# Hybrid decoder block on eight cores: attention results transposed by DMAs, the mixers' norm summed on GpSimd, the merge buffer kept by chunk

## The chip, the cores and the metric

One Trainium2 chip, eight cores. Each core computes one of the eight batch rows (2048 positions, 1024 channels) with the same program; the cores exchange nothing. The time is that of the slowest core, in device microseconds (us). Lower is better.

## The reference

One decoder layer. `h` is the RMS-normed input; three token mixers read it, their results are gated and summed, and two feed-forward nets (FFN) stand around them.

```python
x = x + 0.5 * swiglu_ffn(rms_norm(x, g_ffn1), w_ffn1_in, w_ffn1_out)      # d_ff 2816
h = rms_norm(x, g_mix)
rq, rk, rv, rg, dq, dk, dv, mq, gates = split(h @ w_in)                   # width 13312
ret = retention(rq, rk, rv, positions)            # 4 heads, dk 256, dv 512, chunks of 128
ret = rms_norm(ret) * silu(rg)
dif = diff_attention(rms(dq), rms(dk), dv, lam)   # 8 heads, 2 maps of 64, values 128, causal
#     softmax(q0 k0) - lam * softmax(q1 k1), then @ v
dif = rms_norm(dif, g_diff_out) * (1 - lam_init)
mo  = memory_attention(rms(mq), rms(mk), mv)      # 256 memory tokens, 4 heads of 256
y = sig(gt0)*(ret @ w_br_ret) + sig(gt1)*(dif @ w_br_diff) + sig(gt2)*(mo @ w_br_mem)
x = x + y @ w_o
x = x + 0.5 * swiglu_ffn(rms_norm(x, g_ffn2), w_ffn2_in, w_ffn2_out)
```

## The kernel before

Activations lie transposed in SBUF (channels on partitions), in four tiles `t` of 512 positions. Weights come in blocks of 1 MB through four buffers `wbuf`, loaded by GpSimd's DMA queue in a fixed plan; `W.give` frees a buffer and issues the next load of the plan.

The stages, in time order: first FFN (`ffn("f1")`), the mixers' norm per tile at its end (`after1`, `norm` with `done = ("mix", t)`), retention (`r_proj` projects, `r_core` and `r_tail` compute; 16 units `u = h*4 + t`), its merge (`merge("mr")`), memory attention and its merge, differential attention (`d_proj`, `d_score`, `d_out`, `d_tail`), its merge (`merge("md")`), the output projection `wo` with the second FFN's norms, and the second FFN.

What sets the order of instructions: every piece of work is a generator that yields operations, and `Sched.run` (line 277) plays them against a table of costs. It always emits the operation with the earliest start by these costs, and on a tie the one of higher priority. So an operation's place in its engine's queue is where the costs say that its inputs are ready. Costs that matter here: a 512-column matmul is n/2400 + 0.003 us, an operation on GpSimd 0.2 + n/500 us (line 619), each with 0.06 us for the semaphore. At run time each engine works through its queue strictly in order.

`norm` (line 690) squares eight 128x512 pieces of x on ScalarE, VectorE and GpSimd into three bf16 tiles `nsq`, and adds over channels by eight TensorE matmuls with a constant matrix of 1/1024, one per piece; then ScalarE takes Ln and Exp, and VectorE writes `hT`.

`d_tail` (line 1452) finishes one head and tile: VectorE copies the sums out of PSUM, forms the difference and its sum of squares, scales into the bf16 tile `dn` (two buffers), TensorE transposes the four 128x128 blocks into a PSUM bank (of `d_main`, banks 6 and 7, which the projections use too), and VectorE multiplies that by `gdo`, one value per partition, into `DIF`.

`r_tail` (line 1004) ends a retention chunk with `flip` (line 637), a DMA that transposes 128x512 bf16, issued by SyncE. The four chunks of a head and tile share one dependency record (`RTb[t * 4 + h]`), and a chunk's blocks land 512 columns apart in `RT`.

All operations of a kind have one line, that of their helper: 597 `mm`, 601 `tp` (transpose by TensorE), 608 ScalarE, 612 `stt`, 620 `tt`, 625 `ts` and 631 `cp` on VectorE (620 on GpSimd too), 639 `flip`.

Of the kernel before, what the change touches and what calls it, by code (L numbers as in the profile page):

```python
# [371 lines left out]
def build_program():  # L372
    nc = bass.Bass("TRN2", target_bir_lowering=False)
    es = ExitStack()
    with es:
# [313 lines left out]

        def norm(xap, xb, t, gcol, done):  # L690
            yield ms_pool.free
            m = ms_pool.get()
            for k in range(KC):
                yield nsq_s.free
                i = nsq_s.get()
                e = (("act", "dve") * 4 if done[0] == "f1" else ("act", "dve", "pool", "act", "pool", "act", "dve", "pool"))[k]
                if e == "act":
                    yield act(nsq[i][:, :], xap(k), AF.Square, [xb(k)], [nsqb[i]], TT)
                else:
                    yield tt(nsq[i][:, :], xap(k), xap(k), ALU.mult, [xb(k)], [nsqb[i]], TT, eng=e)  # L700
# [1010 lines left out]
```

How the kernel before makes its waits and increments, by code:

```python
    def emit(self, op):  # L187
# [18 lines left out]
            ids = self.dma_sem_ids[eng]  # L206
            sid = ids[self.dma_rr[eng] % NDMA_SEM]
            self.dma_rr[eng] += 1
            if self.count[sid] > 0:
                deps.append((sid, self.count[sid]))
        need = [tok for tok in deps if self._need(eng, tok)]
        fused = None
        if need and op.fuse and eng in ("act", "dve"):
            fused = need.pop()
        for tok in need:
            self.engs[eng].wait_ge(self.sems[tok[0]], tok[1])
        ins = op.fn(self.engs[eng])
        if fused is not None:
            ins._wait_ge(self.sems[fused[0]], fused[1])
        if op.dma is not None:
            ins.then_inc(self.sems[sid], 16)
            self.count[sid] += 16
            tok = (sid, self.count[sid])
            self.snap[tok] = list(self.clk[eng])
# [26 lines left out]
    def drain(self, toks):  # L251
        for tok in toks:
            if self._need("sp", tok):
                self.engs["sp"].wait_ge(self.sems[tok[0]], tok[1])
# [117 lines left out]
def build_program():  # L372
# [1212 lines left out]
                yield W.load([dep])  # L1585
        sch.spawn(load_consts(), 5)
        sch.spawn(w_start(), 5)
        sch.spawn(main(), 10)
        sch.run()
        P.drain([outb.last_w] + list(outb.readers))
        for q in ("sp",):
            for sid in P.dma_sem_ids[q]:
                if P.count[sid] > 0 and P.clk["sp"][sid] < P.count[sid]:
                    nc.sync.wait_ge(P.sems[sid], P.count[sid])
        build_program.stats = (dict(P.t), dict(P.busy))
    return nc
```

## Time and profile before

| | |
|---|---|
| time, median of 3 runs | 2416.55 us (2415.44 to 2417.32) |
| profiled execution: its own time / span of the slowest core | 2416.2 / 2415.1 us |
| spans of the eight cores | 2411.1 to 2415.1 us |
| TensorE (PE) busy | 2345.1 us, 97%, 13568 matmuls |
| VectorE (DVE) busy | 1248.6 us, 52% |
| ScalarE (ACT) busy | 962.3 us, 40% |
| GpSimd (POOL) busy | 140.7 us, 6% |
| chain that ended last | PE 91%, ACT 3%, DVE 3%, DMA 1%, issue 1% |

```profile
## 2 busy tenths in 40 slices
PE   6999999999999999999999999999999999999998
DVE  5577334485555562112444576777754655344334
ACT  3111110247766764134631487788861121101110
POOL 1000000110000000000000111111100110000000
PEclk9999999999999999999999999999999999999999
```

The span is cut into 40 slices of 60.4 us; a digit is the busy share in tenths. TensorE is at 90% or more in all but the first and the last slice. ScalarE is near full only in slices 24 to 29, the differential attention. A matmul's duration in the profile is longer than the distance between two matmuls that follow each other, since they overlap; what a matmul costs is read from start to start.

### The profile page before, as it was taken

The page shows a single profiled execution, that of the slowest core. Times are in us where ns is not written, and L with a number is a line of the kernel's source. Part 1 is how long each engine was busy: PE and PEld are TensorE (multiplying, and loading weights), DVE is VectorE, ACT ScalarE, POOL GpSimd, SP SyncE. Part 2 cuts the span into 40 slices and gives each one's busy share as a digit, 9 for nine tenths or more (in the row PEclk, how much of TensorE's full clock was granted, in tenths as well). Part 3 has the DMA queues.
Part 4 walks back from the last instruction along what each step waited for, and adds up shares of the span by engine and source line. Part 5 has one row for each costly group of instructions (what it writes and reads, how often), then busy time and mean ns, then how long its engine had stood idle before and what let it go on. Part 6 is the DMA issues. An engine that isn't in the chain of part 4 may idle for free.

```text
span 2415.1 us, 34622 instructions; the slowest of 8 cores (2411.1 to 2415.1 us)
## 1 busy us (share of the span) xinstructions
PE 2345.1 (97%) x13568; PEld 1131.1 (47%) x13568; DVE 1248.6 (52%) x2411; ACT 962.3 (40%) x1647; POOL 140.7 (6%) x173
## 2 busy tenths in 40 slices
PE   6999999999999999999999999999999999999998
PEld 2444444444444444454444465565554444444443
DVE  5577334485555562112444576777754655344334
ACT  3111110247766764134631487788861121101110
POOL 1000000110000000000000111111100110000000
PEclk9999999999999999999999999999999999999999
DMA  8231321342332414242012200200205322211203
GB/s 233 39 58 24 52 41 30 100 110 37 63 56 39 73 25 79 49 74 53 18 18 44 45 2 2 48 7 2 36 2 139 70 44 35 53 35 19 52 18 139
DMA packets 52109, 124.56 MB, mean 52 GB/s; under 512 B 36976, under 2 KB 37232, under 8 KB 40688
## 3 DMA queue, kind: packets, MB, share of 16 engines
q0 software_dynamic: 10512, 75.50, 18.2%
q1 hardware_dynamic: 41440, 46.84, 6.7%
q8 instruction: 114, 1.87, 0.3%
q14 instruction: 43, 0.35, 0.1%
HBM read 172.66 MB, written 16.78 MB: 78 GB/s over the span
## 4 chain that ended last, share of the span: by engine, by line
PE 91%; ACT 3%; DVE 3%; DMA 1%; issue 1%; SPq 0%; DVEq 0%; ACTq 0%; POOLq 0%
PE pw L597 91%; ACT ET L608 2%; DMA wbuf<-w_in 1%; PE pw L601 1%; ACT nrs L608 1%; DMA xT<-x 0%; DVE dU L612 0%; DVE qraw L631 0%; DVE drc L612 0%; DVE dn L612 0%; DVE dU L631 0%; ACT L608 0%; DVE hT L612 0%; DVE mqn L612 0%; ACT nsq L608 0%
## 5 line engine op out<-in xcount | busy, mean ns | idle before, releaser
L597 PE MATMUL pw<-hT,wbuf 128*128 128x512 bf16 x4864 | 1170.3, 381 | 13.2 <-DVE hT L612 4.4
L597 PEld LDWEIGHTS pw<-hT,wbuf 128*128 128x128 bf16 x4864 | 470.9, 98 | 549.0 <-issue 30.0
L608 ACT ACTIVATE sgf<-pw 128x512 f32<-128x512 f32 x176 | 104.2, 596 | 703.7 <-PE pw L597 703.7
L597 PE MATMUL pw<-uu,wbuf 128*128 128x512 bf16 x1408 | 334.4, 379 | 0.0
L597 PE MATMUL pw<-wbuf,hT 128*128 128x512 bf16 x1280 | 305.7, 379 | 1.1 <-DMA wbuf<-w_in 1.1
L608 ACT ACTIVATE ET<-pw 128x1024 bf16<-128x1024 f32 (+1 forms) x288 | 265.8, 973 | 64.3 <-PE pw L597 62.7
L620 DVE TENSOR_TENSOR uu<-pw,sgf 128x512 bf16<-128x512 f32 x176 | 120.9, 690 | 277.6 <-PE pw L597 277.3
L597 PEld LDWEIGHTS pw<-uu,wbuf 128*128 128x128 bf16 x1408 | 137.8, 98 | 165.9
L597 PEld LDWEIGHTS pw<-wbuf,hT 128*128 128x128 bf16 x1280 | 122.6, 98 | 136.0 <-issue 3.6
L597 PE MATMUL pw<-Vd,ET 128*128 128x129 bf16 x2176 | 174.1, 220 | 7.4 <-ACT ET L608 4.2
L612 DVE SCALAR_TENSOR_TENSOR xT<-pw,xT 128x512 f32<-128x512 f32 x192 | 130.7, 689 | 75.7 <-PE pw L597 71.9
L597 PEld LDWEIGHTS pw<-Vd,ET 128*128 128x128 bf16 x2176 | 135.0, 98 | 63.2 <-issue 50.7
L597 PE MATMUL pw<-RT,wbuf 128*128 128x512 bf16 x512 | 118.5, 382 | 0.1
L608 ACT ACTIVATE gsm<-pw 128x512 f32<-128x512 f32 x64 | 38.1, 597 | 185.9 <-PE pw L597 185.8
L597 PE MATMUL pw<-nsq,cbf_sb 128*128 128x512 bf16 (+1 forms) x208 | 72.7, 380 | 24.5 <-DMA cbf_sb<-cbf 9.4
L597 PE MATMUL pw<-dq,dk 64*128 64x256 bf16 (+1 forms) x1152 | 85.3, 265 | 7.6 <-ACT ET L608 5.8
L612 DVE SCALAR_TENSOR_TENSOR x2l<-pw,x2l 128x512 f32<-128x512 f32 x96 | 65.6, 690 | 51.0 <-PE pw L597 49.0
L608 ACT ACTIVATE nrs<-pw,epsc 128x512 f32<-128x512 f32 (+1 forms) x97 | 65.6, 677 | 64.9 <-PE pw L597 64.0
L612 DVE SCALAR_TENSOR_TENSOR x2h<-pw,x2h 128x512 f32<-128x512 f32 x96 | 65.6, 690 | 47.8 <-PE pw L597 46.0
L620 DVE TENSOR_TENSOR Ysum<-pw,gsm 128x512 bf16<-128x512 f32 x32 | 22.1, 691 | 131.5 <-PE pw L597 128.8
L620 DVE TENSOR_TENSOR sgR<-pw,sgt 128x512 bf16<-128x512 f32 x64 | 44.2, 690 | 81.8 <-ACT sgt L608 81.6
L620 POOL TENSOR_TENSOR nsq<-qraw 128x512 bf16<-128x512 f32 x64 | 67.8, 1061 | 290.0 <-DVE qraw L631 222.1
(125 smaller groups left out, 2197.6 us busy)
## 6 DMA issues: line engine op xcount, KB each, us to landing
wbuf<-w_in POOLq DMA_DIRECT2D x26, 1024.0 KB, 10.6
wbuf<-w_ffn_in POOLq DMA_DIRECT2D x21, 1024.0 KB, 10.1
wbuf<-w_ffn_out POOLq DMA_DIRECT2D x10, 1024.0 KB, 9.5
xs<-xT SPq DMA_DIRECT2D x4, 2048.0 KB, 14.2
xT<-x SPq DMA_DIRECT2D x6, 1024.0 KB, 23.5
wbuf<-w_br_ret POOLq DMA_DIRECT2D x4, 1024.0 KB, 10.0
wbuf<-w_mem_kv POOLq DMA_DIRECT2D x4, 1024.0 KB, 11.1
x2l<-xs SPq DMA_DIRECT2D x2, 2048.0 KB, 15.1
```

The source lines that it names most:

```text
L597: return Op("pe", lambda e: e.matmul(out, lhsT=lhsT, rhs=rhs, start=start, stop=stop, **kw), reads, writes, n / 2400.0 + 0.003, 0.17, sign ...
L601: return Op("pe", lambda e: e.transpose(out, in_, identb), reads + [b_cbf], writes, 0.062, 0.17, signal=sig)
L608: return Op("act", lambda e: e.activation(out=out, in_=in_, func=func, **kw), reads, writes, c, 0.08, fuse=("accum_out" not in kw), tab=TA ...
L612: return Op("dve", lambda e: e.scalar_tensor_tensor(out=out, in0=in0, scalar=scalar, in1=in1, op0=op0, op1=op1, **kw), reads, writes, 0.16 ...
L620: return Op(eng, lambda e: e.tensor_tensor(out=out, in0=in0, in1=in1, op=op), reads, writes, c)
```

## The change

It has five parts.

1. The mixers' norm (`done[0] == "mix"`): ScalarE squares all eight pieces in f32 (`acc`, then `sqf`, two buffers), GpSimd adds six of them into `acc`, VectorE adds the last into a bf16 `nsq`, and one matmul takes the place of eight. The two f32 tile pairs lie behind the FFN's tiles, where retention's tiles come later.
2. The attention result: `d_tail` multiplies by the row's scale and by `gdo` (now 128 columns wide, the same on all partitions) in one VectorE operation, and a transposing DMA (`flip`) writes `DIF`. The TensorE transposes, their PSUM bank and the VectorE multiply out of PSUM are gone.
3. `RT` is laid out by chunk: a flip writes 512 adjacent columns under a record of its own, and the merge matmul reads its 512 columns as four runs of 128.
4. The means' factors move from constant matrices into the Ln's `scale`, so `cbf` has 512 columns instead of 768. The second FFN's norms square on ScalarE (six) and VectorE (two) instead of ScalarE (three), VectorE (two) and GpSimd (three).
5. In differential attention the buffer of `("dk", 0)` is given back after head 5 instead of head 3, so that two loads are not issued at once.

```diff
-CB_ID, CB_O1024, CB_BD64, CB_O256, CB_ONE, CB_TRI, CB_N = 0, 128, 256, 384, 512, 640, 768
+CB_ID, CB_BD64, CB_ONE, CB_TRI, CB_N = 0, 128, 256, 384, 512
...
-            RT, RTb = L.one("RT", NT * 16 * TT, BF16, NT * 4)
+            RT, RTb = L.one("RT", NT * 16 * TT, BF16, NT * 16)
...
+            acc, accb = L.many("acc", 2, TT, F32)
+            sqf, sqfb = L.many("sqf", 2, TT, F32)
...
         def norm(xap, xb, t, gcol, done):
...
-                e = (("act", "dve") * 4 if done[0] == "f1" else ("act", "dve", "pool", "act", "pool", "act", "dve", "pool"))[k]
...
-                yield mm(bk(m), ones_d, nsq[i][:, :], k == 0, k == KC - 1, [nsqb[i], b_cbf], [bkb[m]], TT, sig=True)
+            if done[0] != "mix":
...
+                    e = (("act", "dve") * 4 if done[0] == "f1" else ("act", "dve", "act", "act", "act", "act", "dve", "act"))[k]
...
+            else:
+                yield acc_s.free
+                a = acc_s.get()
+                yield act(acc[a][:, :], xap(0), AF.Square, [xb(0)], [accb[a]], TT)
+                for k in range(1, KC):
+                    yield sqf_s.free
+                    i = sqf_s.get()
+                    yield act(sqf[i][:, :], xap(k), AF.Square, [xb(k)], [sqfb[i]], TT)
+                    if k < KC - 1:
+                        yield tt(acc[a][:, :], acc[a][:, :], sqf[i][:, :], ALU.add, [accb[a], sqfb[i]], [accb[a]], TT,
+                                 eng="pool")
+                        sqf_s.put(i)
...
+                yield tt(nsq[n][:, :], acc[a][:, :], sqf[i][:, :], ALU.add, [accb[a], sqfb[i]], [nsqb[n]], TT)
...
+                yield mm(bk(m), ones1, nsq[n][:, :], True, True, [nsqb[n], b_cbf], [bkb[m]], TT, sig=True)
...
-            yield act(nrs[j][:, :], bk(m), AF.Ln, [bkb[m], b_eps], [nrsb[j]], TT, bias=epsc[:, 0:1])
+            yield act(nrs[j][:, :], bk(m), AF.Ln, [bkb[m], b_eps], [nrsb[j]], TT, bias=epsc[:, 0:1],
+                      scale=1.0 / 1024.0)
...
-            o3 = RT[:, (t * 16 + h * 4) * TT:(t * 16 + h * 4 + 4) * TT].rearrange("p (a b) -> p a b", a=4)
-            yield flip(o3[:, :, c * 128:(c + 1) * 128], rets[i][:, :], [retsb[i]], [RTb[t * 4 + h]], 131072)
+            o = (t * 16 + h * 4 + c) * TT
+            yield flip(RT[:, o:o + TT].rearrange("p (e q) -> p e q", e=4), rets[i][:, :], [retsb[i]],
+                       [RTb[t * 16 + h * 4 + c]], 131072)
...
-                    W.give(("dk", g))
                     W.give(("dq", g))
+                if h in (5, 7):
+                    W.give(("dk", h // 6))
...
             for i in range(4):
-                yield ts(dn[j][:, i * 128:(i + 1) * 128], r4[:, i, 0:128], s4[:, i:i + 1], None, ALU.mult, None,
-                         [rawb[i], sb_], [dnb[j]], 128, True)
+                yield stt(dn[j][:, i * 128:(i + 1) * 128], r4[:, i, 0:128], s4[:, i:i + 1], gdo[:, :], ALU.mult, ALU.mult,
+                          [rawb[i], sb_, b_gdo], [dnb[j]], 180)
             dO_s.put(tile)
-            yield d_main.free
-            b = d_main.get()
-            pb = bk(b).bitcast(BF16)
-            for i in range(4):
-                yield tp(pb[:, i * 128:(i + 1) * 128], dn[j][:, i * 128:(i + 1) * 128], [dnb[j]], [bkb[b]], i == 3)
+            o3 = DIF[:, (t * 8 + h) * TT:(t * 8 + h + 1) * TT].rearrange("p (a b) -> p a b", a=4)
+            yield flip(o3, dn[j][:, :], [dnb[j]], [DIFb[t * 8 + h]], 131072)
             dn_s.put(j)
-            yield ts(DIF[:, (t * 8 + h) * TT:(t * 8 + h + 1) * TT], pb[:, 0:512], gdo[:, 0:1], None, ALU.mult, None,
-                     [bkb[b], b_gdo], [DIFb[t * 8 + h]], TT)
-            d_main.put(b)
...
+        def r_src(t, k):
+            o = t * 16 + k // 4 * 4
+            r5 = RT[:, o * TT:(o + 4) * TT].rearrange("p (c e q) -> p c e q", c=4, e=4)
+            return r5[:, :, k % 4, :], RTb[o:o + 4]
```

The change moves instructions. TensorE's queue in the attention, around the first finished tile, before (`dq,dk` scores, `Vd,ET` sums with the values, `hT,wbuf` projections, `cbf_sb,dn` the transposes, `nsq,cbf_sb` the q/k norms):

```order
L597 MATMUL pw<-Vd,ET 128x129 x6
L597 MATMUL pw<-hT,wbuf 128x512
L601 MATMUL pw<-cbf_sb,dn 128x128 x4
L597 MATMUL pw<-Vd,ET 128x129 x8
L597 MATMUL pw<-hT,wbuf 128x512 x2
L597 MATMUL pw<-dq,dk 128x256 x8
```

The same place of the changed kernel:

```order
L597 MATMUL pw<-Vd,ET 128x129 x6
L597 MATMUL pw<-hT,wbuf 128x512 x5
L597 MATMUL pw<-Vd,ET 128x129 x8
L597 MATMUL pw<-hT,wbuf 128x512 x2
L597 MATMUL pw<-dq,dk 128x256 x8
```

The four transposes are gone, and projection matmuls stand where they stood; the scores and value sums keep their order.

TensorE's queue at the start of retention's first unit, before (`qr,kr` the unit's scores, `vR,sD` and `vR,kT` a chunk's output and state, `stbf,qr` the use of the state, `wbuf,hT` projections of the next unit):

```order
L597 MATMUL pw<-wbuf,hT 128x512 x8
L597 MATMUL pw<-qr,kr 128x128 x8
L597 MATMUL pw<-vR,sD 128x512
L597 MATMUL pw<-vR,kT 128x512 x2
L597 MATMUL pw<-stbf,qr 128x512 x2
L597 MATMUL pw<-vR,sD 128x512
L597 MATMUL pw<-vR,kT 128x512 x2
L597 MATMUL pw<-stbf,qr 128x512 x2
```

The same place of the changed kernel:

```order
L597 MATMUL pw<-qr,kr 128x128 x8
L597 MATMUL pw<-wbuf,hT 128x512 x5
L597 MATMUL pw<-vR,sD 128x512
L597 MATMUL pw<-vR,kT 128x512 x2
L597 MATMUL pw<-wbuf,hT 128x512 x4
L597 MATMUL pw<-stbf,qr 128x512
L597 MATMUL pw<-wbuf,hT 128x512
L597 MATMUL pw<-stbf,qr 128x512
L597 MATMUL pw<-vR,sD 128x512
L597 MATMUL pw<-vR,kT 128x512 x2
L597 MATMUL pw<-wbuf,hT 128x512 x5
L597 MATMUL pw<-stbf,qr 128x512 x2
```

Fifteen projection matmuls (5, 4, 1 and 5) now stand between the unit's steps, where before all of them came ahead of it.

## Rows read from the trace of the kernel before

**Rows 1.** Windows: stretch, busy us (x count) PE, PEld, DVE, ACT, POOL; clock, DMA, GB/s
```profile
454.00:500.00 46.00, 46.00 (x214) 20.61 (x212) 35.68 (x53) 15.24 (x21) 6.99 (x8) 1.00 0.38 115
...
1353.00:1800.00 447.00, 422.58 (x4517) 257.51 (x4516) 310.17 (x955) 353.17 (x487) 70.03 (x69) 1.00 0.08 15
```

**Rows 2.** Waits of TensorE, whole span: releaser, us in total, times, longest
```profile
PE pw L597 <- ACT ET L608: 10.0, 29, 0.8
PE pw L597 <- DMA cbf_sb<-cbf: 9.4, 1, 9.4
...
PE pw L597 <- DVE DIF L625: 1.2, 3, 0.7
...
PE pw L601 <- DVE dn L625: 0.9, 1, 0.9
...
PE pw L601 <- DVE qraw L631: 0.5, 2, 0.2
```

**Rows 3.** Timeline of TensorE, end of the first FFN: start, us, operation, count
```profile
511.01 10.09 PE L597 MATMUL pw<-wbuf,hT 128*128 128x512 bf16 x46
520.93 0.59 PE L597 MATMUL pw<-nsq,cbf_sb 128*128 128x512 bf16 x2
```

**Rows 4.** Timeline of TensorE around one group of transposes
```profile
1489.22 0.39 PE L601 MATMUL pw<-cbf_sb,dn 128*128 128x128 bf16 x4
1489.44 0.38 PE L597 MATMUL pw<-hT,wbuf 128*128 128x512 bf16 x1
```

**Rows 5.** Instructions by tile: count, duration ns min/median/max, first and last start
```profile
L612 DVE SCALAR_TENSOR_TENSOR dU<-dU,drc x128: 333/348/1212, 1370.0 to 1794.0; 128x128 f32<-128x128 f32 x128
L612 DVE SCALAR_TENSOR_TENSOR dn<-dU x128: 274/286/294, 1370.5 to 1796.0; 128x128 bf16<-128x128 f32 x128
...
L625 DVE TENSOR_SCALAR dn<-dU,dss x128: 269/285/1273, 1374.8 to 1800.9; 128x128 bf16<-128x128 f32 x128
...
L597 PE MATMUL pw<-DIF,wbuf x256: 379/379/379, 1787.9 to 1884.9; 128*128 128x512 bf16 x128
L625 DVE TENSOR_SCALAR DIF<-pw,gdo_sb x32: 471/483/485, 1378.4 to 1802.1; 128x512 bf16<-128x512 bf16 x32
```

**Rows 6.** Tile rets, retention's transposing DMAs: issue to landing
```profile
DMA to landing us min/median/max: 2.4/2.4/16.6
```

**Rows 7.** Timeline of TensorE, retention's first unit; idle time ahead in brackets
```profile
546.88 0.38 PE L597 MATMUL pw<-vR,sD 128*128 128x512 bf16 x1 [0.94 <-DVE sD L620]
...
548.25 0.86 PE L597 MATMUL pw<-stbf,qr 128*128 128x512 bf16 x2 [0.56 <-ACT stbf L608]
...
551.29 0.59 PE L597 MATMUL pw<-stbf,qr 128*128 128x512 bf16 x2 [1.53 <-DVE rets L612]
...
553.21 1.01 PE L597 MATMUL pw<-stbf,qr 128*128 128x512 bf16 x2 [0.68 <-DVE rets L612]
```

**Rows 8.** Windows, the ten microseconds behind it
```profile
550.00:555.00 5.00, 3.03 (x10) 1.13 (x11) 1.50 (x2) 4.16 (x12) 0.00 (x0) 0.80 0.13 26
555.00:560.00 5.00, 5.00 (x34) 2.72 (x33) 3.20 (x7) 2.52 (x7) 0.00 (x0) 0.86 0.26 52
```

**Rows 9.** Tiles nsq and hT: durations ns min/median/max
```profile
L620 POOL TENSOR_TENSOR nsq<-qraw x64: 1030/1039/1548, 1352.5 to 1729.4; 128x512 bf16<-128x512 f32 x64
...
L608 ACT ACTIVATE nsq<-xT x28: 612/629/632, 8.2 to 522.1; 128x512 bf16<-128x512 f32 x28
...
L620 DVE TENSOR_TENSOR nsq<-x2h x4: 672/1264/1859, 1931.5 to 1949.7; 128x512 bf16<-128x512 f32 x4
...
L612 DVE SCALAR_TENSOR_TENSOR hT<-xT,pvec_sb,nrs x64: 737/743/1657, 17.8 to 541.1; 128x512 bf16<-128x512 f32 x64
```

**Rows 10.** Waits of TensorE, 1880 to 2010 us (output projection)
```profile
PE pw L597 <- DVE nsq L620: 0.8, 1, 0.8
```

**Rows 11.** DMA issues: line, queue, count, KB each, us to landing
```profile
cbf_sb<-cbf SPq DMA_DIRECT2D x1, 192.0 KB, 7.7
```

**Rows 12.** Windows, DMA share and GB/s at the start
```profile
10.00:20.00 10.00, 4.33 (x11) 0.98 (x10) 4.25 (x6) 3.21 (x5) 2.83 (x4) 1.00 1.01 338
```

More of the change, by code:

```diff
@@ L688, in build_program @@
         ms_pool = pool_of(7)
+        acc_s, sqf_s = Slots(range(2)), Slots(range(2))
         def norm(xap, xb, t, gcol, done):
-            yield ms_pool.free
-            m = ms_pool.get()
-            for k in range(KC):
-                yield nsq_s.free
-                i = nsq_s.get()
-                e = (("act", "dve") * 4 if done[0] == "f1" else ("act", "dve", "pool", "act", "pool", "act", "dve", "pool"))[k]
[L697 to L700, printed above, removed]
-                yield mm(bk(m), ones_d, nsq[i][:, :], k == 0, k == KC - 1, [nsqb[i], b_cbf], [bkb[m]], TT, sig=True)
-                nsq_s.put(i)
+            if done[0] != "mix":
+                yield ms_pool.free
+                m = ms_pool.get()
+                for k in range(KC):
+                    yield nsq_s.free
+                    i = nsq_s.get()
+                    e = (("act", "dve") * 4 if done[0] == "f1" else ("act", "dve", "act", "act", "act", "act", "dve", "act"))[k]
+                    if e == "act":
+                        yield act(nsq[i][:, :], xap(k), AF.Square, [xb(k)], [nsqb[i]], TT)
+                    else:
+                        yield tt(nsq[i][:, :], xap(k), xap(k), ALU.mult, [xb(k)], [nsqb[i]], TT)
+                    yield mm(bk(m), ones1, nsq[i][:, :], k == 0, k == KC - 1, [nsqb[i], b_cbf], [bkb[m]], TT, sig=True)
+                    nsq_s.put(i)
+            else:
+                yield acc_s.free
[9 more added lines that the diff above has]
+                        sqf_s.put(i)
+                yield nsq_s.free
+                n = nsq_s.get()
+                yield tt(nsq[n][:, :], acc[a][:, :], sqf[i][:, :], ALU.add, [accb[a], sqfb[i]], [nsqb[n]], TT)
+                sqf_s.put(i)
+                acc_s.put(a)
+                yield ms_pool.free
+                m = ms_pool.get()
+                yield mm(bk(m), ones1, nsq[n][:, :], True, True, [nsqb[n], b_cbf], [bkb[m]], TT, sig=True)
+                nsq_s.put(n)
@@ L1124, in merge @@
                             ap, b_ = src(t, k)
-                            yield mm(bk(z), wt[:, o:o + 128], ap, k == 0, k == nk - 1, [wb, b_], [bkb[z]], TT)
+                            b_ = b_ if isinstance(b_, list) else [b_]
+                            yield mm(bk(z), wt[:, o:o + 128], ap, k == 0, k == nk - 1, [wb] + b_, [bkb[z]], TT)
                         sch.spawn(ev(z, g, t, c), 1)
@@ L1148, in m_kv @@
                 yield act(nsq[i][:, c256], mk, AF.Square, [memTb], [nsqb[i]], 256)
-                yield mm(bk(m)[:, c256], ones_d, nsq[i][:, c256], k == 0, k == KC - 1, [nsqb[i], b_cbf], [bkb[m]], 256,
+                yield mm(bk(m)[:, c256], ones1, nsq[i][:, c256], k == 0, k == KC - 1, [nsqb[i], b_cbf], [bkb[m]], 256,
                          sig=True)
@@ L1181, in m_kv @@
                         yield act(nsq[i][:, c256], bk(bks[dc])[:, c256], AF.Square, [bkb[bks[dc]]], [nsqb[i]], 256)
[L1182 removed]
+                        yield mm(bk(m)[:, c256], ones1, nsq[i][:, c256], dc == 0, dc == 1, [nsqb[i], b_cbf], [bkb[m]],
                                  256, sig=True)
@@ L1217, in m_core @@
                 yield act(nsq[i][:, :], bk(bks[dc]), AF.Square, [bkb[bks[dc]]], [nsqb[i]], TT)
-                yield mm(bk(m), ones256, nsq[i][:, :], dc == 0, dc == 1, [nsqb[i], b_cbf], [bkb[m]], TT, sig=True)
+                yield mm(bk(m), ones1, nsq[i][:, :], dc == 0, dc == 1, [nsqb[i], b_cbf], [bkb[m]], TT, sig=True)
                 nsq_s.put(i)
@@ L1542, in main @@
             sch.spawn(m_first(), 4)
-            yield from merge("mr", lambda t, k: (RT[:, (t * 16 + k) * TT:(t * 16 + k + 1) * TT], RTb[t * 4 + k // 4]), 16, 4, 0,
+            yield from merge("mr", r_src, 16, 4, 0,
                              g_banks, lambda t: (lambda: all(("rt", 12 + t, c) in flags for c in range(4))))
@@ L1608, in _consts @@
     cbf[:, CB_ID:CB_ID + 128] = np.eye(128)
-    cbf[:, CB_O1024:CB_O1024 + 128] = 1.0 / 1024.0
     cbf[0:64, CB_BD64:CB_BD64 + 64] = 1.0 / 64.0
     cbf[64:128, CB_BD64 + 64:CB_BD64 + 128] = 1.0 / 64.0
-    cbf[:, CB_O256:CB_O256 + 128] = 1.0 / 256.0
     cbf[:, CB_ONE:CB_ONE + 128] = 1.0
```

17 lines of the change are left out of this document (8 added, 9 removed).

## The prediction

> **What bounds the kernel now.** I read the table of 40 slices first: TensorE is at nine tenths or more from the second slice to the last but one, and the granted clock is full nearly throughout. The kernel is bound by TensorE's queue, and an edit is worth what it takes out of that queue, or out of the idle time in it. Next the windows by stage. At the end of the first FFN, where the mixers' norm runs, TensorE has no idle time at all: 46.00 of 46 us [rows 1]. In differential attention it is busy 422.6 of 447 us, with ScalarE beside it at 353.2 [rows 1]; only there could another engine take over. Then TensorE's waits: the longest is for ScalarE's exponentials, 10.0 us in 29 pieces of at most 0.8, the next 9.4 us for the constants at the start [rows 2]. Last the timeline, since a matmul's listed duration overlaps the next: from start to start 46 matmuls of 512 columns take 520.93 - 511.01 = 9.92 us, so one costs 0.216 us [rows 3].
>
> **Mixers' norm.** Four norms with eight matmuls each become four with one: 28 fewer, 28 x 0.216 = 6.0 us, out of a stretch in which TensorE never idles, so all of it counts. What takes their place is off TensorE: 5 more squares per norm on ScalarE, 4 x 5 x 0.63 = 12.6 us [rows 9] where it is busy 15.2 of 46 us [rows 1], and 24 adds on GpSimd. But the one matmul now stands behind a serial chain (squares, six adds, VectorE's add), in the place where the planner's costs put it, and every matmul behind it waits if the chain is late. The planner takes 0.2 + 512/500 + 0.06 = 1.28 us per add. No row shows an add of two f32 tiles; the nearest, GpSimd's product of 512 columns, has a median of 1.04 us and at most 1.55 [rows 9]. At 1.04 the chain is early and nothing waits. At 1.55 each norm is 6 x (1.55 - 1.28) = 1.6 us late, 6.5 us for four. I take +0.5, near the median.
>
> Here a row speaks against the change. VectorE's write of `hT`, with two SBUF inputs, takes 0.743 us in the median and up to 1.657, its `dU` operation 0.348 and up to 1.212, GpSimd's product 1.039 and up to 1.548 [rows 5, 9]: each is sometimes held for about the length of one operation of the other. The Trainium skill (SBUF — State Buffer, its section on what contends) says that a VectorE instruction with two SBUF inputs and a GpSimd instruction that reads SBUF share one read interface, and that the later one fully blocks. By that rule the chain of adds stretches where `hT` of the tile before is written next to it, and the time goes towards the late end above; the maxima of these rows agree with it. I weigh it as a rival below.
>
> **Attention results.** Out of TensorE's queue go 32 groups of four transposes; the group at 1489.22 is followed at 1489.44, so 32 x 0.22 = 7.0 us [rows 4]. With them go the waits that belong to them: for the bank that VectorE's `DIF` operation held 1.2 us, for `dn` 0.9 and for `qraw` 0.5, 2.6 in all [rows 2]. Some of it will be spent waiting for ScalarE instead; I take half, 1.3. On the other side ScalarE is at 79% of this stage (353.2 of 447), and a queue that gets denser waits more often for the exponentials: I take 1.0 off. That makes -7.3; the bounds are 0 (ScalarE sets the pace) and -9.6.
>
> VectorE: 128 scalings of 0.285 us become 128 operations with two SBUF inputs. Nearest rows are 0.286 (one tile read twice) and 0.348 (`dU`) [rows 5]; with the second that is +8.1 us. 32 x 0.483 = 15.5 us of `DIF` go [rows 5]. VectorE gets 7.4 us lighter, at 310 of 447 us.
>
> SyncE gets 32 flips. In retention a flip lands after 2.4 us in the median and 16.6 at worst [rows 6]. Two things wait for it. First, `dn` has two buffers: the tile after next is at least 10 of the 288 score pairs later, at 447/288 = 1.55 us each 15.5 us, and the VectorE operation that refills `dn` would hold VectorE's queue if the flip took longer. Second, the merge: its first matmul starts at 1787.9 and the last `DIF` is written at 1802.1 [rows 5]; the matmuls of the last tile stand behind 3 x 48 x 0.216 = 31 us of others, so they start at about 1819, and even the worst landing comes in time. Both cost nothing. SyncE's queue holds nothing else there until the reloads of x, which follow the merge's first half.
>
> **Start of retention.** The order of TensorE's queue changes here. Before, all projections that could run stand ahead of the first unit, and its serial chain leaves TensorE idle 0.94 + 0.56 + 1.53 + 0.68 = 3.7 us [rows 7]. Behind that idle time the granted clock is 0.80 and 0.86 in two windows of 5 us, that is, part of the time at the lower of the two levels (1.2 of 2.4 GHz): 0.20 x 5 + 0.14 x 5 = 1.7 us [rows 8]. Now 15 projection matmuls, 3.2 us, stand between the unit's steps. Bounds: 0 (the chain is as long as before and the wait moves to the steps without filler) and -5.4. I take -3.0, most of the filler and little of the clock. At retention's end the queue is as before.
>
> **The merge's reads.** 512 matmuls read `RT` as four runs of 128 columns. No row shows such a read. Nothing gained is one bound; the other is four matmuls of 128 columns in its place, 0.22 against 0.216 us [rows 3, 4], 512 x 0.004 = 2 us, and with the readings' rounding 3. I take 0, since the number of columns is the same. The flips' separate records free SyncE only: TensorE has no wait on `RT` in its list.
>
> **The rest.** The second FFN's norms lose GpSimd: VectorE's squares there take 1.264 us in the median and up to 1.859 beside it [rows 9], and TensorE waited 0.8 us for one [rows 10]; -0.5, bounds 0 and -1. `cbf` is 64 KB shorter: the start moves 338 GB/s [rows 12], so 0.2 us; the bounds are 0 and, by its own landing, 7.7/3 = 2.6 us [rows 11]. I take -0.2. The later return of `("dk", 0)` delays loads whose readers are heads away: 0.
>
> **Sum.** -6.0 + 0.5 - 7.3 - 3.0 - 0.5 - 0.2 = -16.5 us. From the profiled execution's 2416.2 (span 2415.1; the median of the runs is 2416.55) that gives 2399.7: I predict 2400 us. The terms' own bounds make 2393 to 2407.
>
> **Rivals.**
> (a) ScalarE paces the attention and the transposes were hidden. For it: 353 of 447 us busy, and its exponentials are TensorE's first releaser. Against: TensorE's share is 95%, ScalarE's 79%. Time: 2416.2 - 9.2 = 2407.0.
> (b) The waits go too: the rest of the 2.6 us (1.3), all of the 5.4 us at retention's start (2.4 more), and half of the 10.0 us for the exponentials as VectorE and the PSUM banks get freer (5.0). For it: a bank fewer is asked of a pool of two. Against: exponentials are not made faster. 2399.7 - 8.7 = 2391.
> (c) The norm's matmuls come late, by the contention above, 1.55 us per add, and the merge's reads cost 3: 2399.7 + 6.0 + 3 = 2408.7.
> (d) The other side, slower: an add of two different f32 tiles on GpSimd takes about twice what the product of one tile takes, or more. ScalarE's queue is paced by it too, since `sqf` has two buffers and the FFN's gates wait behind the squares. From 1.28 us per add TensorE waits 24 x (add - 1.28); the gain is gone at 1.28 + 17/24 = 2.0 us, and at 2.4 us the time is 2399.2 + 26.9 = 2426. For it: six adds in series without slack in the plan. Against: the product reads both its inputs as well, and takes 1.04.
>
> **Chances.** Forecast 0.57, (a) 0.20, (b) 0.11, (c) 0.08, (d) 0.04. The measurement tells about 0.2%, 5 us, from no change: faster means below 2411.7. The forecast, (b) and (a) lie below by 4 us and more, (c) by 3: faster 0.91, same 0.05, slower 0.04. The range, 2390 to 2411, holds (a) to (c); outside are (d) and the far ends.
>
> **What would show it.** TensorE's queue at the end of the first FFN: four lone `nsq` matmuls with no idle time ahead of them; GpSimd's `acc` adds at about 1.04 us, below 1.28. Attention: the stage from the first score to the last about 7 us shorter, busy share of TensorE still near 95%, waits for ScalarE not above 13 us, `dn` operations near 0.35 us, flips landing in 2 to 3 us. Retention's first unit: idle time of 1 us or less in place of 3.7 and a granted clock above 0.9 in the windows behind it. The matmuls on `RT` still 0.216 apart. I would be wrong if the attention kept its length with longer waits for `ET` (a), or if idle time stood ahead of the lone norm matmuls (c, d).

## The result

The changed kernel takes 2409.3 us in the median, the kernel before in the same rounds 2417.0: ratio 0.9967 (95% interval 0.9956 to 0.9978), 0.33% faster. That is 7.8 us by the medians and 8.0 by the ratio, of the 16.5 forecast; the time lies inside the range, and near the prediction's cases (a) and (c) rather than its forecast. Neither (a) nor (c) is the cause, so that the range holds it is luck. Some executions of any version (three of nine here, one of nine before) are longer by some per cent, at a lower granted clock on half of the cores, and all ratios leave them out.

Where versions that ran on different occasions are compared below, it is by their ratios to the kernel before of the same rounds; 0.1% is 2.4 us.

### The profile page after: what moved, and what is told of

It is laid out like the page before. It is cut to its first block, busy times and chain, and to the rows that moved or that the text cites. A ratio compares the mean times of both kernels' runs of the same rounds, so it can differ in the third digit from the quotient of the medians.

```text
span 2408.9 us, 34080 instructions; the slowest of 8 cores (2395.6 to 2408.9 us)
## 1 busy us (share of the span) xinstructions
PE 2319.3 (96%) x13160; PEld 1122.9 (47%) x13412; DVE 1240.9 (52%) x2375; ACT 976.0 (41%) x1679; POOL 149.4 (6%) x173
## 4 chain that ended last, share of the span: by engine, by line
PE 88%; ACT 5%; DVE 2%; DMA 2%; POOL 1%; issue 1%; SPq 0%; POOLq 0%; DVEq 0%; ACTq 0%
PE pw L597 88%; ACT ET L608 3%; POOL acc L620 1%; DMA RT<-rets 1%; ACT nrs L608 1%; DMA wbuf<-w_in 0%; DMA xT<-x 0%; PE pw L601 0%; ACT stbf L608 0%; ACT L608 0%; DVE dn L612 0%; DVE dU L631 0%; DVE mqn L612 0%; ACT sqf L608 0%; DVE qraw L631 0%
## 5 line engine op out<-in xcount | busy, mean ns | idle before, releaser
L597 PE MATMUL pw<-hT,wbuf 128*128 128x512 bf16 x4727 | 1153.8, 382 | 25.4 <-DVE Tm L620 10.4
L597 PE MATMUL pw<-wbuf,hT 128*128 128x512 bf16 x1235 | 300.3, 379 | 2.9 <-DMA wbuf<-w_in 0.5
L597 PE MATMUL pw<-Vd,ET 128*128 128x129 bf16 x2176 | 173.6, 220 | 11.3 <-ACT ET L608 5.2
L612 DVE SCALAR_TENSOR_TENSOR rets<-pw,ssq,sgR 128x512 bf16<-128x512 f32 x64 | 47.8, 747 | 70.8 <-ACT ssq L608 60.5
```

The source lines that it names most:

```text
L597: return Op("pe", lambda e: e.matmul(out, lhsT=lhsT, rhs=rhs, start=start, stop=stop, **kw), reads, writes, n / 2400.0 + 0.003, 0.17, sign ...
L612: return Op("dve", lambda e: e.scalar_tensor_tensor(out=out, in0=in0, scalar=scalar, in1=in1, op0=op0, op1=op1, **kw), reads, writes, 0.16 ...
```

## The profile after

The profiled execution took 2409.9 us, on its slowest core, 6. The list of cores (span, mean granted clock) comes first. Before, they lay within 4 us of each other (2411.1 to 2415.1); now they lie 13.3 us apart.

```profile
core 1: 2395.6 us, clock 0.996
...
core 6: 2408.9 us, clock 0.993
```

Cutting the span where tensors first enter TensorE's queue shows where this comes from (us, read from the first matmul of each kind in the trace by tile):

| from ... to | before, core 1 | after, core 1 | after, core 6 |
|---|---|---|---|
| first `uu` matmul to first projection | 435.0 | 431.4 | 431.5 |
| to first `vR,sD` | 43.1 | 40.0 | 40.0 |
| to first merge matmul on `RT` (retention) | 382.3 | 384.0 | **398.9** |
| to first `dq,dk` | 429.8 | 428.7 | 428.6 |
| to first `DIF` matmul (attention) | 428.8 | 420.7 | 419.5 |
| to first `Ysum` matmul | 97.2 | 97.0 | 96.8 |
| to the end | 529.9 | 526.5 | 526.4 |

Every stage is equal or shorter but one: retention takes 384.0 to 398.9 us over the eight cores, where it took 379.3 to 382.3. What TensorE waits for, whole span, core 6, answers to [rows 2] (its trace holds 13160 of 13412 matmul records, so a little of this idle time is not real):

```profile
PE pw L597 <- ACT ET L608: 10.7, 34, 0.8
PE pw L597 <- DVE Tm L620: 10.4, 3, 5.6
...
PE pw L597 <- DMA cbf_sb<-cbf: 7.2, 1, 7.2
...
PE pw L597 <- DVE nsq L620: 1.9, 5, 0.5
```

The second line is new in its size, with single waits of up to 5.6 us; in retention these add up to 2.5 to 9.7 us by core. VectorE's timeline there shows what holds `Tm` up, which is not work on `Tm` (start, us, operation, idle time ahead and its releaser):

```profile
610.74 0.68 DVE L620 TENSOR_TENSOR Tm<-pw,cosT 128x512 f32<-128x512 f32 x1
617.26 0.75 DVE L612 SCALAR_TENSOR_TENSOR rets<-pw,ssq,sgR 128x512 bf16<-128x512 f32 x1 [5.84 <-DMA RT<-rets]
617.93 1.28 DVE L620 TENSOR_TENSOR Tm<-pw,sinT 128x512 f32<-128x512 f32 x2
```

`rets` has two buffers. This is the fourth `rets` of its unit, and it waits until the flip that reads its buffer is done. The chain of waits at the same place names that flip, 11.28 us long, and GpSimd's queue in the same microseconds shows two 1 MB loads issued just behind its start:

```profile
605.95 11.28 DMA RT<-rets
617.24 0.02 issue
617.26 0.75 DVE rets L612
618.01 0.61 DVE Tm L620
```

```profile
606.19 0.53 POOL L352 DMA_DIRECT2D wbuf<-w_in  x1 [13.70 <-PE pw L597]
607.91 0.53 POOL L352 DMA_DIRECT2D wbuf<-w_in  x1 [1.19 <-PE pw L597]
```

TensorE then waits, and starts again at the lower clock (timeline, then windows with the granted clock as the third number from the end):

```profile
618.76 5.28 PE L597 MATMUL pw<-hT,wbuf 128*128 128x512 bf16 x12 [5.57 <-DVE Tm L620]
```

```profile
615.00:620.00 5.00, 1.24 (x4) 0.44 (x5) 2.74 (x5) 0.00 (x0) 0.00 (x0) 0.78 1.03 167
620.00:625.00 5.00, 4.78 (x16) 1.93 (x16) 2.38 (x4) 0.00 (x0) 0.00 (x0) 0.54 0.81 148
```

Twelve matmuls take 5.28 us instead of 12 x 0.216 = 2.6. The same comes again at 833.75 (4.15 us of wait, then 14 matmuls in 6.08 us instead of 3.0). So the two waits, 9.7 us, cost about 5.7 more in clock, 15.4 in all. The run p_after below, with the same queues and without these waits, takes 383.2 us for retention on core 6 instead of 398.9, 15.7 less. Per core the waits of `rets` for a flip sum to 3.1 us on core 1, 4.0 to 4.7 on cores 3, 4 and 7, 7.6 and 7.7 on 5 and 0, 9.5 on 2 and 10.3 on 6, in the order of the spans but for one pair. Before, they were 0 on all cores but one, which had 0.2.

Why did the kernel before not wait? Its flips were as slow (16.6 us at worst [rows 6]). But on its core 6 the fourth `rets` of the same unit starts at 628.51, behind a dozen other VectorE operations, where its buffer has long been free:

```profile
628.51 0.74 DVE L612 SCALAR_TENSOR_TENSOR rets<-pw,ssq,sgR 128x512 bf16<-128x512 f32 x1
```

The other steps, on core 6. The norm at the end of the first FFN, [rows 3]: the lone matmul, with idle time ahead in three cases of four, and the GpSimd adds and VectorE's last add behind it ([rows 9]):

```profile
465.08 0.38 PE L597 MATMUL pw<-nsq,cbf_sb 128*128 128x512 bf16 x1 [0.45 <-DVE nsq L620]
...
482.18 0.38 PE L597 MATMUL pw<-nsq,cbf_sb 128*128 128x512 bf16 x1 [0.32 <-DVE nsq L620]
```

```profile
L620 POOL TENSOR_TENSOR acc<-acc,sqf x24: 1264/1378/1802, 455.9 to 507.8; 128x512 f32<-128x512 f32 x24
...
L620 DVE TENSOR_TENSOR nsq<-acc,sqf x4: 682/692/1748, 464.2 to 509.4; 128x512 bf16<-128x512 f32 x4
```

Retention's first unit, [rows 7, 8]: idle 1.21 + 1.93 = 3.1 us instead of 3.7, and on core 6 the clock behind it hardly better:

```profile
543.83 0.59 PE L597 MATMUL pw<-stbf,qr 128*128 128x512 bf16 x2 [1.21 <-DVE rets L612]
...
547.00 1.01 PE L597 MATMUL pw<-stbf,qr 128*128 128x512 bf16 x2 [1.93 <-DVE rets L612]
```

```profile
550.00:555.00 5.00, 5.00 (x21) 2.11 (x20) 2.10 (x6) 1.25 (x4) 0.00 (x0) 0.71 0.13 25
555.00:560.00 5.00, 4.95 (x30) 2.50 (x29) 4.40 (x8) 0.75 (x2) 0.00 (x0) 1.00 0.13 26
```

That differs by core, and not by the wait. The same 3.1 us stand on all eight cores, but from 540 to 565 us the granted clock is 0.86 on four of them, 0.93 on one and 1.00 on three: 3.4, 1.7 and 0 us lost. Before it was 0.93 on all eight. The run oldrt below shows what it costs, core 0 and then core 6 in the same execution (retention 381.6 and 378.3 us):

```profile
540.00:565.00 25.00, 21.85 (x100) 9.75 (x100) 11.68 (x21) 15.54 (x39) 0.00 (x0) 0.86 0.11 22
```

```profile
540.00:565.00 25.00, 21.86 (x113) 10.19 (x112) 14.71 (x25) 18.38 (x46) 0.00 (x0) 1.00 0.16 28
```

Attention and merge, [rows 5, 6]: the new `dn` operation, the flips' landing, and the merge's matmuls on `RT`, each 379 ns as those on `DIF` were before:

```profile
L612 DVE SCALAR_TENSOR_TENSOR dn<-dU,dss,gdo_sb x128: 335/351/1037, 1381.9 to 1799.6; 128x128 bf16<-128x128 f32 x128
...
DMA to landing us min/median/max: 2.4/2.4/10.8
```

```profile
L597 PE MATMUL pw<-RT,wbuf x512: 379/379/379, 937.5 to 1116.9; 128*128 128x512 bf16 x171
```

## The experiments

Theory: the loss is part 3's records. A record is what the planner keeps for a tile: who wrote it last and when. The four chunks of a head and tile used to share one, so the planner, which takes a flip to wait for the flip before it under the same record, believed that `rets` buffers came free late, and placed the fourth `rets` far down VectorE's queue. With a record per flip it places it as soon as its own price of a flip allows (0.5 + 0.66 + 2.0 = 3.2 us by its table), and there the real flip, which took 6.8 to 11.3 us in the two places where `rets` waited on each core, is not back. Rivals: the layout by chunk (strided runs slow the flip or the merge); the norm (retention starts from another state of the queues); the loads as such. The forecast's own step had a price of zero for all of part 3.

**rets3**: the changed kernel with a third `rets` buffer.

```
+            r2, r2b = L.many("rets1", 1, TT, BF16)
+            rets, retsb = rets + r2, retsb + r2b
-        Tm_s, rets_s, sgt_s = Slots(range(5)), Slots(range(2)), Slots(range(2))
+        Tm_s, rets_s, sgt_s = Slots(range(5)), Slots(range(3)), Slots(range(2))
```

> The changed kernel with a third buffer `rets`. Theory A (in the changed kernel VectorE's queue is held in retention by a flip whose `rets` buffer it needs, 3.1 to 10.3 us a core, and TensorE runs dry behind it): VectorE has no wait for `RT<-rets`, TensorE no wait for `Tm` above 1 us, all eight spans lie within 4 us of each other, time 2396 us (2393 to 2399), ratio to the kernel before 0.9915. Rival B (the norm's adds at 1.28 us and more, and the order of retention that they bring, cost the time): the flip waits go, but the time stays at 2405 to 2410.

Measured: 2399.8 us, ratio 0.994 (0.9926 to 0.9954), cores 2394.2 to 2398.7. No `rets` waits for a flip. On core 6 the fourth one stands at the same place as in the changed kernel, behind the first `Tm` operation, and goes without a wait, 6.2 us behind the second:

```profile
605.90 0.75 DVE L614 SCALAR_TENSOR_TENSOR rets<-pw,ssq,sgR 128x512 bf16<-128x512 f32 x1 [1.38 <-ACT ssq L610]
610.24 0.75 DVE L614 SCALAR_TENSOR_TENSOR rets<-pw,ssq,sgR 128x512 bf16<-128x512 f32 x1 [3.00 <-ACT ssq L610]
612.11 0.74 DVE L614 SCALAR_TENSOR_TENSOR rets<-pw,ssq,sgR 128x512 bf16<-128x512 f32 x1
```

That is 9.5 us below the changed kernel by the medians, 0.27% or 6.5 us by the two ratios to the kernel before, and a little above the range expected. Retention still takes 385.1 to 386.8 us, more than before. TensorE has a wait of 3.1 us for `sgR` there on every core, up to 2.7 for `kT` and up to 2.3 for weights. A third buffer changes the planner's order in other places too, so why this is left stays open.

**oldrt**: the changed kernel with part 3 taken back, layout and records.

```
-            RT, RTb = L.one("RT", NT * 16 * TT, BF16, NT * 16)
+            RT, RTb = L.one("RT", NT * 16 * TT, BF16, NT * 4)
-            yield flip(RT[:, o:o + TT].rearrange("p (e q) -> p e q", e=4), rets[i][:, :], [retsb[i]],
-                       [RTb[t * 16 + h * 4 + c]], 131072)
+            yield flip(o3[:, :, c * 128:(c + 1) * 128], rets[i][:, :], [retsb[i]], [RTb[t * 4 + h]], 131072)
```

> The changed kernel with `RT` laid out and recorded as before (one record for a head's four chunks, merge reads adjacent columns). Theory A1 (the separate records let the planner put the fourth `rets` of a unit early, ahead of a flip that is slow): the waits of VectorE for `RT<-rets` are under 1 us, time 2396 to 2400. Theory A2 (the waits come from the phase in which weight loads meet the flips, which the norm's part moved): waits of 3 to 10 us stay, time 2405 to 2410.

Measured: 2397.4 us, ratio 0.9926 (0.9912 to 0.994). Retention takes 378.3 to 381.7 us and no `rets` waits for a flip. SyncE's queue waits for its own flips again (52.3 us on core 1), as in the kernel before. Part 3 in the changed kernel costs 0.41%, 10 us, by the ratios (11.9 by the medians, but the kernel before was 1.8 us faster in these rounds); without it the change makes 0.74% instead of 0.33%. This version beats both kernels. The layout is not what makes flips slow: they land after 2.4 us in the median and 13.7 to 16.8 at worst here, 15.2 to 17.0 before, and 13.7 to 15.8 in the changed kernel.

**late**: the changed kernel, with the buffers of `rv` and `rg` given back (and so the next loads issued) only behind the unit's last flip.

```
-                        W.give(("rv", h))
-                        W.give(("rg", h))
+                        sch.spawn(r_give(u, h), 3)
```

`r_give`, left out here, waits for the flag of the unit's fourth flip and then gives both back.

> The changed kernel with the buffers of the value and gate weights given back (and so the next loads issued) only after the unit's last flip is issued. Theory A: no flip of those units has a load beside it, VectorE's waits for flips are under 2 us, time 2394 to 2401, provided that the later loads are still in time (a wait of TensorE for `wbuf` under 1 us). Rival B: 2405 to 2410, the waits for flips no part of it.

Measured: 2452.2 us, ratio 1.0154 (1.014 to 1.0168). The expectation failed. On core 2 the loads go out at 607.77 and 609.49, and `rets` waits longer than ever (waits between 540 and 945 us):

```profile
DVE rets L612 <- DMA RT<-rets: 25.5, 3, 11.1
PE pw L597 <- DVE Tm L620: 20.4, 3, 8.7
```

What the planner moves by a few microseconds only lets loads and flips meet elsewhere. The run says that the wait for a flip can cost far more than it does in the changed kernel; it does not tell the theories apart.

**nomix**: the changed kernel with all norms as before.

```
-            if done[0] != "mix":
+            if True:
-                    e = (... ("act", "dve", "act", "act", "act", "act", "dve", "act"))[k]
+                    e = (... ("act", "dve", "pool", "act", "pool", "act", "dve", "pool"))[k]
```

> The changed kernel with all norms as before (squares on three engines, eight matmuls, GpSimd in the second FFN's norms too). Theory A1 (records): the waits for flips stay, 28 matmuls come back, time 2411 to 2416. Theory A2 (phase, moved by the norm): the waits go, time 2400 to 2405. The norm's own gain by my prediction is 5.5 us.

Measured: 2411.6 us, ratio 0.9984 (0.9974 to 0.9994). The waits for flips stay (4.0 to 11.3 us per core, the most on core 2), so the norm does not bring them in:

```profile
DVE rets L612 <- DMA RT<-rets: 11.3, 2, 6.3
```

The norms, those of the second FFN among them, are worth only 0.17%, 4 us, in this comparison, in which both kernels carry the waits; p_mix below has the mixers' norm without them.

The next runs replace every transposing DMA by a plain copy of the same 128 KB, in the same order and queue, which separates placing from the flip's own time:

```
-            return Op("sp", lambda e: e.dma_start(out=out, in_=in_, transpose=True), reads, writes, 0.35,
+            src = in_.rearrange("p (e q) -> p e q", e=4)
+            return Op("sp", lambda e: e.dma_start(out=out, in_=src), reads, writes, 0.35,
```

**p_before**: the kernel before with plain copies.

> The kernel before with its 64 flips as plain copies (transposition left out). Every flip was waited for by nothing but SyncE's own queue, so all theories expect no change: within 0.1% of the kernel before, 2413 to 2418, and SyncE's own wait for its flips, 61 us, mostly gone. If it is faster by more than 2.4 us, the flips cost something in the kernel before that no wait shows.

Measured: 2415.7 us, ratio 0.9999 (0.9988 to 1.0009). As expected in time; but SyncE's own wait for its copies, core 1, is nearly what its wait for flips was (60.9 us, 12.2 at most, in the kernel before): that part of the expectation failed. A plain copy is held up as well, for up to 15.0 us here.

```profile
SPq L216 <- DMA RT<-rets: 52.9, 19, 10.7
```

**p_after**: the changed kernel with plain copies.

> The changed kernel with all 96 flips as plain copies of the same 128 KB by the same queue, in the same order: the data of retention and attention stay untransposed, so this part of the computation is left out. Theory 1 (a rets waits for the flip of the tile in its buffer, and the flip is slow because it is a transposing DMA that meets loads): a plain copy lands in 2 to 4 us in nearly all cases, the waits of VectorE's rets for it vanish (under 1 us), time 2395 to 2400. Rival (any SyncE transfer beside a 1 MB load is held up for 10 us): landings of 10 us and more stay, the waits stay at 3 to 10 us, and the time at 2405 to 2411.

Measured: 2396.8 us, ratio 0.9922 (0.9908 to 0.9936), 0.45% or 11 us below the changed kernel by the ratios. No `rets` waits for a copy on any core. The queues of TensorE, VectorE and ScalarE through retention are those of the changed kernel, operation by operation, and the fourth `rets` goes at once, while copies still land after up to 13.9 us on core 6 (tile `RT`), which theory 1 did not expect:

```profile
610.37 0.75 DVE L612 SCALAR_TENSOR_TENSOR rets<-pw,ssq,sgR 128x512 bf16<-128x512 f32 x1 [3.00 <-ACT ssq L608]
612.23 0.74 DVE L612 SCALAR_TENSOR_TENSOR rets<-pw,ssq,sgR 128x512 bf16<-128x512 f32 x1
```

```profile
L640 SPq DMA_DIRECT2D RT<-rets x64: 464/465/529, 544.7 to 938.1; - x64
...
DMA to landing us min/median/max: 1.9/2.0/13.9
```

So both conditions are needed: the early place, and a flip slow enough at just that place. A copy is issued in 465 ns and lands in 2.0 us where the flip takes 1190 ns and 2.4, and the second copy of the unit, for which the fourth `rets` waits, is issued at 606.8, 0.3 us ahead of the first load, and still lands after 2.0 us; the second flip in the changed kernel, 0.24 us ahead of its first load, took 11.28. A copy can be as slow as a flip, but not at the place where `rets` waits for it.

**p_onerec**: the same with one record for four chunks; the new layout stays.

```
-            RT, RTb = L.one("RT", NT * 16 * TT, BF16, NT * 16)
+            RT, RTb = L.one("RT", NT * 16 * TT, BF16, NT * 4)
-                       [RTb[t * 16 + h * 4 + c]], 131072)
+                       [RTb[t * 4 + h]], 131072)
```

> As the plain-copy version of the changed kernel (the transposition is left out here too), but with one record for the four chunks of a head and tile, as before the change. Theory 1: if plain copies land fast, records do nothing: within 0.1% of the plain-copy version of the changed kernel, 2395 to 2400. If plain copies land late too, this version has no waits for them and is faster than the plain-copy changed kernel by 5 to 12 us. Rival (the layout costs the time): no difference between the two, and both at 2405 to 2411.

Measured: 2397.7 us, ratio 0.9923 (0.9909 to 0.9937), the same as p_after, with retention at 378.3 to 381.7 us as in oldrt; the new layout costs nothing in the merge's reads (428.3 us for the merge's stage, as in oldrt). The order of VectorE's queue shows what the record alone does: the piece at the unit discussed above, + in the changed kernel, - with one record and the new layout.

```
 L620 TENSOR_TENSOR Tm2<-pw0,cosT 128x512
+L612 SCALAR_TENSOR_TENSOR rets1<-pw2,ssq,sgR1 128x512
 L620 TENSOR_TENSOR Tm3<-pw0,sinT 128x512
 ...
 L620 TENSOR_TENSOR sD0<-pw3,cret_sb 128x512
 L620 TENSOR_TENSOR sgR0<-pw0,sgt1 128x512
-L612 SCALAR_TENSOR_TENSOR rets1<-pw2,ssq,sgR1 128x512
```

With one record the queues of TensorE, VectorE and ScalarE through retention are those of oldrt, operation by operation. So the placing comes from the records and not from the layout. By which of its rules the planner arrives at it is read from its code, not tried. In real time the two settings were only compared with layout and records together (oldrt); one record with the new layout was not run with transposing DMAs. Nor were part 3 alone on the kernel before, and the changed kernel with a planner that expects its flips 10 us later.

**p_small**: p_after, with the loads of retention's weights for heads 1 to 3 cut to 128 of 4096 columns.

```
-        dst = self.tiles[k][:, 0:n]
+        m = 128 if tag[0] in ("rqk", "rv", "rg") and tag[1] > 0 else n
+        dst, ap = self.tiles[k][:, 0:m], ap[:, 0:m]
```

> The plain-copy version of the changed kernel (all SyncE transfers are copies, the transposition is left out) with retention's weight loads for rqk, rv and rg of heads 1 to 3 cut to 128 of their 4096 columns; the rest of these weights is left out too, the order of the queues stays. In the plain-copy version copies land after 2.0 us in the median and 11 to 14 at worst. Theory 1 (it is a 1 MB load issued beside it that holds a copy up): the copies behind the first head land in 2.0 to 3 us, and what is late is in head 0 alone or gone; the waits for weights in retention (2.0 us) go, time 2392 to 2396. Rival (late copies have another cause): landings of 10 us and more stay in heads 1 to 3.

Measured: 2395.9 us, ratio 0.9917 (0.9898 to 0.9936). The windows around the unit above, core 6 of p_after and then of p_small (the last two numbers: DMA engines' share, GB/s):

```profile
610.00:620.00 10.00, 9.19 (x46) 4.17 (x45) 9.08 (x16) 2.64 (x8) 0.00 (x0) 1.00 1.00 159
```

```profile
610.00:620.00 10.00, 8.70 (x46) 4.06 (x46) 8.85 (x17) 2.84 (x6) 0.00 (x0) 1.00 0.08 27
...
920.00:930.00 10.00, 9.95 (x47) 4.56 (x47) 2.68 (x4) 4.76 (x11) 0.00 (x0) 1.00 1.00 166
```

The four copies issued from 603 to 618 us land after 2.1 us at most, where in p_after they took 6.7 in the median and 12.5 at worst. Up to 750 us no copy takes more than 4.1 us, where p_after has 13.9. Between 860 and 925 us, where full loads of other weights fill the engines again (share 1.00), copies land after up to 13.8 us, and between 800 and 850 us up to 8.1: the expectation of 3 us for all three heads holds only where no other load is left. It is the full DMA engines that hold a copy up. That the same holds for the transposing DMA is read from its times and the loads beside it in the changed kernel; it was not tried.

**p_attn**: the kernel before with the attention part alone, plain copies: the diff's hunks on `d_tail`, `gdo`, the constants and the later return of `("dk", 0)` (part 5), the rest of `norm` and `RT` as before.

> The kernel before with the attention part of the change alone (results transposed by SyncE, one weight load for a group of four, constants for it), and all SyncE transfers as plain copies, so the transposition is left out. The stage from the first score to the last is 9 to 10 us shorter than in the kernel before, start and other stages as before: 2405 to 2408. By the prediction on record it would be 7.3 us, 2409. Rival (part of the attention's gain came from elsewhere in the change): 5 us or less, 2411 and more.

Measured: 2405.2 to 2405.6 us, ratio 0.9958 (0.9942 to 0.9974), as expected. From the first score to the merge takes 419.5 to 419.8 us against 428.8 to 430.6 in p_before: 10.3 less in the mean of the cores. A part of this is the clock: five cores of p_before lose 1.7 us each to the lower clock in this stage and take 430.4 to 430.6 us, the other three 428.8 to 429.2, and in p_attn no core has that loss. Like for like the part gives 9.3 us.

**p_mix**: the kernel before with the norm's part alone, plain copies: the diff's hunk on `norm` for `mix` with `acc` and `sqf`, the constants as before.

> The kernel before with the mixers' norm alone changed (squares added on GpSimd, one matmul with ones per norm) and its 64 SyncE transfers as plain copies (transposition left out). The stage from the first uu to the first projection 431.5 us and the next 40.0 (before 435.0 and 43.1), other stages as before: 2407 to 2411, 6.5 us below the plain-copy version of the kernel before (2415.7). By the prediction on record the norm gives 5.5 and retention's start 3.0 together, 8.5. Rival (the norm's gain is lost again in retention, since its retention starts from another state of the queues): 2 us or less, 2413 to 2416.

Measured: 2405.9 us, ratio 0.996 (0.9947 to 0.9973), 0.39% or 9.4 us below p_before by the ratios, more than expected. The first two stages are 431.5 and 40.0 us as expected; the whole stretch from the first `uu` matmul to the merge's first on `RT` is 849.7 to 853.0 us against 857.4 to 859.6, in the mean 7.7 less. The rival fell. With the attention's 9.9 us (0.41%) it makes 19.3; p_after, with all parts, stands 18.6 (0.77%) below p_before. The parts add up to what the change should give, and neither of the two carries the loss.

**p_poolcost**: oldrt with plain copies and a dearer GpSimd add in the planner's table.

```
-                c = 0.2 + n / 500.0
+                c = 0.2 + n / 420.0
```

> The changed kernel with RT's layout and records as before, plain copies in place of flips (transposition left out), and the planner's cost of a GpSimd operation raised from 0.2 + n/500 to 0.2 + n/420 us (for 512 columns 1.22 to 1.42), near the 1.38 us measured. The matmul of each mixers' norm then stands later in TensorE's queue, and its wait for the sums (2 us in four norms) goes: 2.0 us below the plain-copy version with one record (2396 to 2398), so 2394 to 2396. Rival (the norm's result is then late for the projections instead): no change, within 1 us.

Measured: 2400.8 us, ratio 0.9938 (0.9925 to 0.9951), 0.15% or 3.6 us above p_onerec by the ratios. The expectation failed. The waits for `nsq` become one of 1.9 us, and what stands behind the norm is late instead: the stage up to the first `vR,sD` goes from 40.0 us to between 46.2 and 46.5, and retention is 1.8 us shorter in the mean of the cores. Between 450 and 550 us, core 2:

```profile
PE pw L597 <- DVE Tm L620: 2.7, 1, 2.7
PE pw L597 <- DVE sgR L620: 2.5, 1, 2.5
PE pw L597 <- DVE nsq L620: 1.9, 1, 1.9
```

## Why the prediction was wrong

The sum of what the parts give was close, -16.5 us forecast against -18.6 with plain copies and -17.9 in oldrt, but by luck in part: the norm's term was too large and those of retention's start, the attention and the last stage too small. The change got 7.8, because one step with no price in the sum costs 10 to 11.

**The step that failed** is "The flips' separate records free SyncE only", with "At retention's end the queue is as before": a price of 0 for part 3's records. That they free SyncE is so (its wait for its own flips, 60.9 us before, is gone); "only" is wrong. It looked at who waits for `RT`, which is the merge, and not at who waits for the flip as a reader of `rets`, which is VectorE: 3.1 to 10.3 us per core. And it did not ask what the record does to the planner: it was the record that kept the fourth `rets` away from its flip. The forecast had both facts in hand, a flip of up to 16.6 us [rows 6] and only two buffers, and used them for `dn` in attention, where it found 15.5 us of slack, but not for `rets`. The order of VectorE's queue in retention would have shown it.

**Mixers' norm**, -6.0 + 0.5, and **start of retention**, -3.0: together -8.5 forecast, -7.7 measured up to the merge (p_mix), -9.4 in time. The split was wrong. An add takes 1.38 us and not 1.04, above the planner's 1.28; it comes late, and TensorE waits 0.45 + 0.32 + 0.50 us for `nsq` itself and 1.12 and 0.71 for `nrs` and `Tm` behind it: 3.1 us on every core, where the kernel before had one wait of 0.4. So +2.7 in place of +0.5, and -3.3 for the norm. The prediction's own rule, 24 x (add - 1.28), gives 2.4 with the measured add; its sign of being wrong, idle time ahead of the lone norm matmuls, was seen. Case (c)'s mechanism is there, with 1.38 in place of 1.55 per add. The rest, 4.4 us, came with the new order at retention's start and behind it, but not as forecast: the first unit's idle time fell by 0.2 to 0.8 us instead of nearly 3, and the clock behind it is full on some cores and lower on others.

The prediction weighed a rule of the Trainium skill (SBUF — State Buffer, "Who interferes with whom") here. By that rule the later of a VectorE instruction with two SBUF inputs and a GpSimd instruction that reads SBUF is blocked. The adds of up to 1.80 us, and VectorE's add of up to 1.75 where its median is 0.69, agree with it; why the median of GpSimd's adds is 1.38 us no run here shows.

**Attention**, -7.3: too small, -9.3 like for like by p_attn, near the bound of -9.6. All of the transposes' waits went (2.6 us). The waits for exponentials did not rise by the 1.0 taken: on cores whose traces hold all matmul records they are 10.0 to 10.3 us before (p_before among them) and 9.9 after. The 10.7 shown above is core 6's, whose trace lacks records. Case (a) is refuted. Of (b), the rest of the 2.6 us came; what it hoped for at retention's start and from the exponentials did not. The flips in attention cost nothing, as said: 10.0 to 11.5 us at worst by core, not the 2 to 3 expected, but below the 15.5 of slack. The `dn` operation at 0.351 us was right (0.348 taken).

**The merge's reads**, 0: right, a matmul every 0.216 us in either layout.

**The rest**: `cbf` gave nothing that shows. Its landing takes 5.2 to 7.7 us by core before and 4.6 to 7.8 after, and the time to the first `uu` matmul is 66.6 to 70.0 us with the long constants (before, p_before, p_mix) and 66.7 to 69.9 with the short ones (the changed kernel, p_after), so neither the 0.2 taken nor the bound by its own landing can be told. The last stage takes 528.3 to 529.4 us in the mean of the cores with the second FFN's norms as before (the kernel before, p_before, p_mix, nomix) and 526.9 to 527.7 with the new ones (the changed kernel, p_after, p_onerec, oldrt): 1 to 2 us against 0.5. TensorE's wait for `nsq` in the output projection (0.8 us) is gone.

**The range.** The prediction says that the terms' own bounds make 2393 to 2407; added up as it states them they make 2392 to 2420. They did not hold a term for the records.

## What to carry over

A record (or semaphore) that looks too coarse may be what keeps a consumer away from a slow producer: before it is split, ask who else waits for the same transfer, as a reader of its source buffer too, and compare the order of that engine's queue. Where a planner takes a DMA to come back after a fixed time, look at the landing's maximum beside its median, and give the source tile a buffer more where the maximum is above the reuse distance. A stall of TensorE costs more than its length where the granted clock falls behind it. Measuring the parts of a change by themselves shows which price was wrong: here two parts together gave about what the whole should give, and the one priced at nothing took 10 to 11 us of it back.

## What was not expected of the hardware

- A small SBUF-to-SBUF DMA depends on what else fills the DMA engines: 128 KB land in 2.0 us as a copy and 2.4 as a transposing DMA in the median. Where 1 MB loads bring the engines' share to 1.00, the slowest take 11.2 to 13.9 us by core as a copy (p_after) and 13.7 to 15.8 as a transposing DMA (the changed kernel). With the loads cut, 2.1 us at the same place.
- The transposing DMA holds its issuing queue for 1.19 us in either layout of `RT`, the copy for 0.465 in the new one and 0.594 in the old (p_before, where it lands after 2.3 us in the median).
- A GpSimd add of two f32 tiles (128x512) took 1.26 to 1.80 us, median 1.38, where the product of one tile with itself into bf16 takes 1.04 [rows 9].
- Behind waits of 5.57 and 4.15 us the granted clock of a stretch of 5 us was 0.54, and 12 and 14 matmuls took about twice their time: 5.7 us more on 9.7 of waits.
- The same idle time of TensorE, 3.1 us in the same unit, cost 3.4 us of clock on four cores of one execution and nothing on the other four (oldrt). This alone makes retention 381 to 382 us or 378.3.
